# 128 slots per expert pass, and a head that loads x first and the delta-key weights tile by tile

## The edit

The number of slots per pass goes from 96 to 128 (at most 11 passes instead of 13; the buffers that depend on it grow or move). The loads at the head go out as x, the identity, two dk tiles, the rest of the constants, and then the other weights. dk is loaded in four tiles with a semaphore each; dk, dq, dv and q lie in memory tile by tile. ScalarE makes the high half of x before those of the weights, VectorE takes over the remainder of part 0 from GpSimd, and the waits on the constants stand later on every engine.

```diff
-CAP = 96
+CAP = 128
 MAXP = (SEQ * TOP_K + NE * (CAP - 1)) // CAP
...
-        disp = m(6144, 192, NT)
+        disp = m(6144, 2 * CAP, NT)
-        hot1 = m(9920, 96)
+        hot1 = m(9920, CAP)
-        atl = r_view("atl", "M", 10800, 8 * CAP)[:, :].rearrange("p (b j c) -> p b j c", b=2, j=4)
+        atl = r_view("atl", "M", 10752, 8 * CAP)[:, :].rearrange("p (b j c) -> p b j c", b=2, j=4)
...
-            width = 256 if name == "kvab" else 512
-            return v[:, 0:KT * width].rearrange("p (k n) -> p k n", k=KT)[:, :, j * P:j * P + P]
+            if name == "kvab":
+                return v[:, 0:KT * 256].rearrange("p (k n) -> p k n", k=KT)[:, :, 0:P]
+            return v[:, j * SUB:j * SUB + SUB].rearrange("p (k n) -> p k n", n=P)
...
-        P1_LOW_V = [n for n in range(20) if n % 2]
+        P1_LOW_V = [0] + [n for n in range(20) if n % 2]
...
-            sp.dma_start(cst[:, :], A["consts"]).then_inc(consts_in, 16)
             sp.dma_start(h, A["x"][0].rearrange("(t p) d -> p t d", p=P)).then_inc(x_in, 16)
+            sp.dma_start(ident, A["consts"][:, 0:P]).then_inc(ident_in, 16)
+
+            def load_dk(layer, j):
+
+                at = ring.slot["dk"] * SLOT + j * SUB
+                c = KT * (C_DK + j * P)
+                sp.dma_start(ring_mem[:, at:at + SUB], A["w_in"][layer][:, c:c + SUB]).then_inc(dk_in[j], 16)
+
+            load_dk(0, 0)
+            load_dk(0, 1)
+            sp.dma_start(cst[:, P:], A["consts"][:, P:]).then_inc(consts_in, 16)
...
+                    if name == "dk":
+                        for j in range(0 if wait else 2, 4):
+                            load_dk(layer, j)
+                        continue
...
-            pe.wait_ge(consts_in, 16)
             pe.wait_ge(rel_in, 48)
...
             pe.wait_ge(x_in, 16)
+            pe.wait_ge(ident_in, 16)
...
+                turned_hi(xTh, 0)
                 for n in range(HI_BUFS):
                     high(n)
-                turned_hi(xTh, 0)
...
+                turned_lo(xTl, xTh, 0)
+                low(0)
                 low(1)
-                turned_lo(xTl, xTh, 0)
+                low(3)
                 for i in range(4):
                     v.tensor_copy(hT[:, 4 * (i % 2):4 * (i % 2) + 4, (i // 2) * P:(i // 2) * P + P],
                                   ps[i][:, :].rearrange("p (j q) -> p j q", j=4)).then_inc(tr_d, 1)
-                low(3)
...
-    a["w_in"] = tiled(w_in, [512, 256, 512, 512, 512, 512, 32, 512] + [512] * 6)
+    a["w_in"] = tiled(w_in, [P] * 4 + [256] + [P] * 12 + [512, 32, 512] + [512] * 6)
```

More of the change, by code:

```diff
@@ L498, in build @@
         next_layer = sem("next_layer")
+        ident_in = sem("ident_in")
+        dk_in = [sem(f"dk_in{j}") for j in range(4)]
         first_in = [sem(f"first_in{s}") for s in range(MIX_SLOTS)]
@@ L720, in _ @@
             g = nc.gpsimd
-            pool.wait_ge(consts_in, 16)
             with pool.Fori(0, DEPTH) as l:
@@ L760, in _ @@
                 pool.wait_ge(params_in, l * (16 * N_PARAMS) + 16 * N_PARAMS)
+                pool.wait_ge(consts_in, 16)
                 pool.wait_ge(p1_ev, 23)
@@ L911, in _, with loaded @@
             pe.wait_ge(x_in, 16)
+            pe.wait_ge(ident_in, 16)
             with pe.Fori(0, DEPTH) as l:
-                def loaded(r, name):
+                def loaded(r, name, j=0):
+                    if name == "dk":
+                        pe.wait_ge(dk_in[j], l * 16 + 16)
+                        return
                     if name in ("dk", "dq", "dv", "kvab"):
@@ L935, in p1_halves @@
                 def p1_halves(n):
-                    loaded(ring, P1_PARTS[n][0])
+                    loaded(ring, *P1_PARTS[n])
                     if n in P1_LOW_V:
@@ L1008, in _ @@
                 for c in range(4):
+                    pe.wait_ge(consts_in, 16)
                     pe.wait_ge(sq_done, c + 1)
@@ L1480, in _ @@
             one = scal[:, 3:4]
-            act.wait_ge(consts_in, 16)
             with act.Fori(0, DEPTH) as l:
@@ L1497, in high @@
                 def high(n):
-                    name = P1_PARTS[n][0]
-                    if name in ("q", "z", "pu"):
+                    name, j = P1_PARTS[n]
+                    if name == "dk":
+                        act.wait_ge(dk_in[j], l * 16 + 16)
+                    elif name in ("q", "z", "pu"):
                         act.wait_ge(full[ring.slot[name]], ring.full[name])
@@ L1548, in _ @@
                 high(24)
+                act.wait_ge(consts_in, 16)
                 act.wait_ge(params_in, l * (16 * N_PARAMS) + 16 * N_PARAMS)
@@ L1840, in _ @@
                 low(19)
+                dve.wait_ge(consts_in, 16)
                 dve.wait_ge(p1_ev, 17)
```

## The program it belongs to

```python
proj = x @ w_in                      # q, k, v, delta q, k, v, z, a/b, pool, gates
aq, ak, av, dq, dk, dvv, dz, dab, pu, gates = jnp.split(proj, points, axis=-1)
o_delta = delta_branch(dq, dk, dvv, dz, ...)       # short conv, silu, chunked delta rule
h = layer_norm(DEEPNORM_ALPHA * h + mixer, ...)
# layer 1
top_logit, top_idx = lax.top_k(x @ router_w, 2)
for e in range(8):
    out = out + combine[..., e:e + 1] * swiglu(x, wg[e], wu[e], wd[e])
```

## Where the time went without the edit

| | |
|---|---|
| time, median of 3 | 2048.54 us (2048.47 to 2052.19) |
| profiled execution, its time / its span | 2051.09 us / 2049.5 us |
| TensorE, VectorE, ScalarE, GpSimd busy in the span | 93%, 65%, 54%, 13% |
| mean granted clock | 0.964 |
| chain that ended last | 86% TensorE, 5% VectorE, 3% ScalarE, 1% DMA |
| products of `w_hi` with `xgh` (128*96, 512 columns) | 896, 399 ns each |
| 2 MB loads of `moe_wd` | 24 into the ring and 32 into M |
| 1300 to 1400 us | TensorE 99.04, VectorE 91.33, ScalarE 79.89 us busy; DMA share 0.99, 378 GB/s |
| 0 to 12 and 12 to 24 us | TensorE 3.92 and 2.35 us busy; DMA 295 and 314 GB/s |

### Its profile

One profiled execution on the slowest core, in us unless ns is written; L12 is line 12 of the kernel. 1 busy time (PEld: TensorE's weight loads), 2 busy tenths in 40 slices (PEclk: granted clock), 3 DMA queues, 4 the chain that ended last, 5 costly groups with the idle time before them and its releaser, 6 DMA issues.

```text
span 2049.5 us, 34796 instructions
## 1 busy us (share of the span) xinstructions
PE 1901.8 (93%) x13744; PEld 1379.2 (67%) x13744; DVE 1322.8 (65%) x1529; ACT 1106.2 (54%) x1368; POOL 266.6 (13%) x229
## 2 busy tenths in 40 slices
PE   6999999899978989999789999999999999999993
PEld 6867764399968766764467676676767667676672
DVE  5533431355557423422279899998989989899995
ACT  3552112044425542112057887878788787877872
POOL 4603221220005403312100000000000000000001
PEclk9999999999988999999889999999999999999996
DMA  7520205694433321116669999999999999999971
GB/s 256 205 83 9 79 3 204 280 322 173 154 149 101 133 83 43 44 42 256 238 227 373 358 384 365 369 372 367 372 356 388 368 365 374 362 376 355 384 281 69
DMA packets 42082, 498.05 MB, mean 243 GB/s; under 512 B 5176, under 2 KB 5592, under 8 KB 13168
## 3 DMA queue, kind: packets, MB, share of 16 engines
q1 hardware_dynamic: 33504, 467.90, 59.6%
q0 software_dynamic: 8464, 28.53, 4.5%
HBM read 478.58 MB, written 17.83 MB: 242 GB/s over the span
## 4 chain that ended last, share of the span: by engine, by line
PE 86%; DVE 5%; issue 3%; ACT 3%; DMA 1%; POOL 1%; ACTq 0%; SPq 0%; DVEq 0%; POOLq 0%; another core or an unknown queue 0%
PE ps L905 85%; DVE M L1781 1%; DVE lo_ring L1778 1%; ACT M L1477 1%; PE ps L1432 1%; ACT w_hi L1477 1%; DVE M L1778 1%; DVE h L1781 1%; DMA ring<-in_w_in 1%; DVE M L1784 0%; ACT p_hi L1477 0%; ACT L1477 0%; DVE lnst L2029 0%; POOL lnst L771 0%; PE ps L1090 0%
## 5 line engine op out<-in xcount | busy, mean ns | idle before, releaser
L1778 DVE TENSOR_TENSOR lo_ring<-ring,w_hi 128x1024 fp32r<-128x1024 f32 x387 | 463.6, 1223 | 49.2 <-ACT w_hi L1477 46.8
L1477 ACT ACTIVATE w_hi<-ring 128x1024 fp32r<-128x1024 f32 x387 | 402.2, 1057 | 72.8 <-PE ps L905 71.8
L1778 DVE TENSOR_TENSOR lo_extra<-M,w_hi 128x1024 fp32r<-128x1024 f32 x288 | 349.0, 1224 | 39.0 <-ACT w_hi L1477 36.2
L905 PE MATMUL ps<-w_hi,xgh 128*96 128x512 f32 x896 | 357.5, 399 | 4.8 <-DVE lo_ring L1778 4.8
L905 PE MATMUL ps<-w_hi,xgl 128*96 128x512 f32 x896 | 354.8, 396 | 0.0
L1477 ACT ACTIVATE w_hi<-M 128x1024 fp32r<-128x1024 f32 x288 | 303.5, 1059 | 67.7 <-PE ps L905 67.7
L1477 ACT ACTIVATE M<-ps 128x512 f32<-128x512 f32 (+3 forms) x258 | 136.4, 538 | 354.3 <-PE ps L905 271.3
L905 PEld LDWEIGHTS ps<-M 64*64 64x64 f32 (+3 forms) x5458 | 180.5, 139 | 82.2 <-issue 67.0
L905 PE MATMUL ps<-M 64*64 64x64 f32 (+3 forms) x5458 | 212.8, 233 | 21.3 <-ACT M L1477 12.3
L1778 DVE TENSOR_TENSOR M<-M,ps 128x512 f32<-128x512 f32 (+2 forms) x176 | 108.4, 621 | 183.6 <-PE ps L905 151.0
L905 PE MATMUL ps<-lo_ring,xgh 128*96 128x512 f32 x576 | 226.7, 394 | 0.0
(11 more groups left out here) (190 smaller groups left out, 2746.7 us busy)
## 6 DMA issues: line engine op xcount, KB each, us to landing
ring<-in_moe_wg SPq DMA_DIRECT2D x41, 2048.0 KB, 8.4
ring<-in_moe_wu SPq DMA_DIRECT2D x32, 2048.0 KB, 8.7
M<-in_moe_wd SPq DMA_DIRECT2D x32, 2048.0 KB, 8.5
ring<-in_w_in SPq DMA_DIRECT2D x24, 2048.0 KB, 7.5
M<-in_moe_wu SPq DMA_DIRECT2D x24, 2048.0 KB, 9.5
ring<-in_moe_wd SPq DMA_DIRECT2D x24, 2048.0 KB, 9.0
M<-in_moe_wg SPq DMA_DIRECT2D x16, 2048.0 KB, 8.4
ring<-in_ffn_w SPq DMA_DIRECT2D x9, 2048.0 KB, 10.4
```

What stands on the lines that cost most here:

```text
L905: return t.matmul(o, a, b, start=start, stop=stop, skip_group_check=shared)
L1477: return nc.scalar.activation(o, i, func, **kw)
L1778: return v.tensor_tensor(o, a, b, op)
```

## Expected

It took the head to hang on VectorE's convolution chain, delayed by TensorE's late start, and the expert stage to lose no work. Terms -8.5 - 1 + 3 + 1 + 1.2 = -4.3 us gave 2044.2 us, range 2038 to 2050.5.

## On the chip

Faster: a run takes 0.6% less time than it did.

The changed kernel takes 2037.1 us (median of 8 runs, 2032.37 to 2045.61), against 2048.57 us for the kernel before (8 runs, 2046.71 to 2052.96). The ratio is 0.994 with a 95% interval of 0.9924 to 0.9957. The time fell by 11.5 us where 4.3 us were forecast, and it lies 0.9 us under the range. The profiled execution took 2037.63 us.

The account below looks back on a forecast made before the run.

Parts of the forecast that it names:

- 128 slots leave eight passes, so nothing is removed.: Expert stage: 896 products are 8 passes of 112, one per expert, and 128 slots still leave 8 passes.
- weight loads should stay hidden: Expert products: 96-wide stationaries start every 0.23 to 0.24 us, 128-wide under 256 moving columns every 0.12 us, so loads stay hidden.
- the strongest way to the other side: Expert products: the wider stationary adds 4 ns on each of 4032, 16 us, ending near 2060 us; slower by over 0.2%: 0.10.
- The price of the width: Expert stage at 128 slots: about 3 us for transposes, perhaps 1 us from VectorE, 1.2 us for gather, row transfers and last write.
- 3 us for transposes: Expert passes: transposes move 128 columns for 96, 36 a pass, at most 0.02 us more each, about 3 us.
- 1 for VectorE: Expert passes: two-half evacuations grow by some 0.1 us each, nine a pass; perhaps 1 us reaches TensorE.
- 1.2 for the gather and rows: Expert stage: the gather, the wider row transfers and the last write add 1.2 us.
- The head: 8.5 us in the first layer and 1 in the second.: Layer heads: first layer's convolution chain starts some 8.5 us earlier; second layer loses four splits ahead of x, gaining about 1 us.
- dq should have landed by then, and the convolution chain starts some 8.5 us earlier: First layer's head: after two tiles taking 7.75 us, dq has landed; the chain starts some 8.5 us earlier and what follows moves along.

## Review

### Why the prediction was wrong

**The main cause.** The kernel became faster because an expert product whose stationary operand has all 128 columns, at a pitch of 512 bytes, follows its predecessor sooner than one with 96 columns at 384 bytes. The median step between 512-column expert products fell from 231 to 227 ns (the mean from 232.4 to 229.0, by 3.5 before rounding), and a pass has 504 of them (3 for each of 112 up and gate products and 56 down products of two halves, 336 + 168): 504 x 3.5 ns = 1.8 us a pass. In the pass between the first two writes of expert rows the 496 steps from product to product took 115.7 us before and 114.1 us after. With 128 slots and the old head the kernel took 2037.2 us, ratio 0.9942, as good as the full change's 0.994; with the new head and 96 slots it took 2049.33 us, ratio 0.9989 (0.9977 to 1.0). With 96 slots, but the stationary operands padded by zeros to 128 columns, the pass took 119.6 us against 121.3 for 96 columns. Most of this is the width: with the pitch of 512 bytes in both, the mean step is 231.0 ns with 96 columns and 228.8 with 128, and the pass 120.6 and 119.6 us. The pitch alone, from 384 to 512 bytes at 96 columns, brought the mean from 232.4 to 231.0 ns.

**"128 slots leave eight passes, so nothing is removed."** Right: the counts are the same. But the conclusion that the expert stage could only lose was wrong. The step that failed is "weight loads should stay hidden", taken to mean that the pace stays. It was read from a 128-wide stationary under 256 moving columns, at 0.12 us, beside 0.23 to 0.24 us for 96 wide under 512. Two rows rounded to 10 ns cannot tell 227 from 231 ns, and the difference of 3.5 ns in the mean, times 4,032 products, is 14 us before the wider transposes are paid. The forecast had even named 4 ns a product as the strongest way to the other side; its size was nearly right and its sign was wrong.

**The price of the width.** Forecast: 3 us for transposes, 1 for VectorE, 1.2 for the gather and rows, 5.2 in all. The zero-padded kernel with 96 slots lets the share of the passes be read: 120.24 - 119.63 = 0.61 us a pass, 4.9 us over eight. So the total came out near the forecast, but not its parts. Between the first two writes the steps between transposes took 4.14 us in the changed kernel and 3.60 us in the zero-padded one: 0.54 us a pass, 4.3 us over eight, where 3 were forecast. Little is left for VectorE, although the evacuation that leaves the remainder of the activations grew from 550 to 689 ns. What the gather ahead of the first pass and the last write cost was not separated.

**What the pace alone does not explain.** From the second layer's first norm to the last one, the time fell from 1032.8 to 1022.2 us, by 10.6 us. The seven stretches between writes give 849.08 - 841.71 = 7.4, the first pass's own share of the pace 1.1. The remaining 2.1 us fit the clock at the start of the first pass: before, the first twelve products ran 0.43 us apart at the lower level (granted clock 0.66 from 1040 to 1050 us), at 128 slots none did (1.00 from 1038 to 1048 us, where their first ones lie); 12 x (0.427 - 0.231) = 2.4 us, an estimate. The three traces with 128 slots show the full clock there, all five with fewer slots a spell at the lower one, the zero-padded kernel too (0.74 from 1037 to 1050 us). What differs just ahead of it is the gather of the tokens, whose 32 matmuls move 128 columns instead of 96. That this sets the clock was not tested.

**The head: 8.5 us in the first layer and 1 in the second.** The start was nearly right: the first projection matmul came at 16.1 us, from 23.25, against 14.2 in the forecast. The step that failed is "dq should have landed by then, and the convolution chain starts some 8.5 us earlier". The third dk tile was split only at 22.2 us and the first of dq at 28.3, when they had landed. The chain started 1.7 us earlier, ran slower at first (the first remainder 2.22 us instead of 1.22, while GpSimd made one too), and ended 0.8 us earlier. With GpSimd's small parameter loads held back until dq had landed, dq's first split started at 20.15 us instead of 28.34 and the dk splits ran without a wait: so it is these loads, which the change lets go at 1.85 us instead of 7.92 (they no longer wait for the constants), that slowed the weights. The bytes of the hardware queue, which carries the weights, say it too: from 6 to 12 us it moves 1,076 KB in the changed kernel and 2,458 KB with the small loads held back. In the changed kernel GpSimd's queue moved only 86 KB in that time, in 133 packets, and these took 51% of the DMA engines' time, the hardware queue's 427 packets 50%. Of such a meeting the Trainium skill, "DMA: Bandwidth & Descriptors", section "Queues, rings and completion order", says that an engine takes the queues it has work for in turn, a packet at a time; the trace agrees in that the two queues shared the engines' time about evenly, while strict turns would not give 133 packets beside 427. Holding the loads back did not bring the 8.5 us either: VectorE then waited for the parameters, and the chain started at 29.68 us. In the second layer the way from the first transpose to the first projection matmul went from 8.2 to 6.6 us; the kernel with the old head and 128 slots took 7.3 there, so 0.7 to 1.6 us, as forecast.

**How the errors add up.** Head: forecast -9.5, measured 0 to -4.7 by the interval of the kernel with the new head and 96 slots (2.3 at its middle). Expert stage: forecast +5.2, measured -10.6 in the two traces. The head fell short by some 7 us and the expert stage was off by some 16 us the other way. That the forecast had the right sign and missed the time by only 7.1 us was luck.

**Why the step is shorter stays open.** The weight load takes 161 ns with 96 columns, 174 with 112 and 188 with 128, so the load got longer while the step got shorter. The Trainium skill, "TensorE: Matmul & The Clock Gate", section "LDWEIGHTS (loading the stationary operand)", puts a load at columns / 1.2 ns, an estimate of 27 ns more for 32 more columns; the trace agrees in the difference, with 188 against 161 ns. The mean step is 232.8 ns with 112 columns at a pitch of 448 bytes and 228.8 with 128 at 512. The Trainium skill, "TensorE: Matmul & The Clock Gate", section "Weight-path perf modes — Fast Weight Load (FWL) and DoubleRow", has a faster weight path that is on "when the number of weights is 128 and the input dtype is not FP32". A condition on exactly 128 would fit a step between 112 and 128, but here the pitch changed as well, the measured load is no shorter at 128, and no run here shows whether that path is on.

### What to carry to other kernels

Where thousands of equal matmuls follow each other, read the step to the nanosecond over many pairs before a width is called free or dear: 3.5 ns times 4,032 is 14 us, more than the 11.5 us of the whole change. In this kernel a stationary operand of 96 columns under 512 moving ones was worth padding to 128 with zeros, as the output rows were there anyway; that had the whole gain in pace and none of the price in transposes and evacuations. When a start is moved forward, follow every load that the next steps need to its landing, and ask which small transfers the lifted wait sets free ahead of it.

### What the runs showed of the hardware

- Step between 512-column products by stationary width, medians: 231 ns at 96 columns (pitch 384 bytes), 230 at 96 (pitch 512), 232 at 112 (pitch 448), 227 at 128 (pitch 512). The loads of the stationary took 161, 161, 174 and 188 ns.
- Small loads from GpSimd's queue cost the large ones more than their bytes: from 6 to 12 us 86 KB of them took 51% of the DMA engines' time, and with them in flight dq's first split started 8.2 us later (28.34 against 20.15 us).
- The clock falls in different places in different executions, even where the code is the same. In the out-projection of both layers the kernel before ran at the full clock (1.00 from 372 to 378 us); the kernel with 128 slots and the old head, whose mixer is the same code, had a spell at the lower clock there (0.50 from 369 to 375 us), as the changed kernel had (0.63 from 372 to 378 us). The second layer's mixer took 396.7 us before and 393.3 us both with the slots alone and with the head alone. A single trace therefore doesn't price a change in the mixer to better than about 3 us.
